# Head of a fused 8-core layer reordered: eight weight slots ahead of the far tokens, the far sums of squares between near projection tiles

## Chip, cores and metric

One Trainium2 chip, all 8 cores, each running the same program on its own tokens, without messages between cores. The metric is the device time in microseconds of the slowest core.

## What is computed

One layer of a hybrid backbone in float32: 1024 latent tokens and 128 context tokens of 1024 features.

```python
mod = silu(cond) @ ada_w + ada_b            # six rows of 1024: sh1, sc1, g1, sh2, sc2, g2
h = rmsnorm(x, norm1_g) * (1 + sc1) + sh1
z = h @ w_in                                # 1280 columns: 512 ssm, 256 pool, 512 conv
y_ssm = ssm_mixer(z[:, :512])               # two-way diagonal complex scan, then a gate
y_pool = pool_mixer(z[:, 512:768])          # windows 2, 4, 8, 16
y_conv = conv_mixer(z[:, 768:])             # a * sigmoid(g), 31 taps, LayerNorm, silu
x = x + g1 * (concat(y_ssm, y_pool, y_conv) @ w_out)
h2 = rmsnorm(x, norm2_g) * (1 + sc2) + sh2
x = x + g2 * ((silu(h2 @ ffn_w1) * (h2 @ ffn_w3)) @ ffn_w2)
out = rmsnorm(x, final_g)                   # and the final scan states of the context
```

## The kernel before

**Tokens.** Each core owns 128 latent and 16 context tokens. Because the scan runs through all tokens, it also computes the scan's chunk states of the other 896 latent tokens. There are three token sets, features on partitions: near `W` (own tokens with halos, and the context; 128x2688), far `A` (512 tokens, 128x4096) and far `B` (384 tokens, 128x3072). As float32 they are 1344, 2048 and 1536 KB.

**Streams.** Nearly all DMAs are issued by SyncE, in program order. The weights come as 67 chunks of 128x2048 (1024 KB) into a ring. `SLOT` gives the slot of each chunk; slots 0 to 3 are of their own (`RING`), slots 4 to 7 lie on the region of `wc` and were used for the feed-forward part only. `chunk(i)` waits, by `used`, for the last user of its slot. Chunks 0 to 7 are the first third of the modulation weights, 8 to 12 are `w_in` (8 to 10 near columns, 11 and 12 the ssm columns), 13 on the other modulation rows. Parameters `pv` are 297 KB, constants `kc` 651 KB, and the input and output matrices of the scan, `braw` and `cc`, 512 KB each.

**Engines in the head.** The order of work on each engine is written out by hand, with semaphores between them.
- GpSimd adds the positions (`pos_add`, lines 419 and 421), which `squares` and so everything on a token set waits for; builds `wc` from `cc` in four calls of `output_weights` (six 128x1152 instructions each, lines 445 to 451); does the pool windows (462 to 472), multiplies the convolution input with its gate (479) and spreads `bb` into `bblk` (486, 488).
- ScalarE squares a token set tile by tile (`squares(g)`, 853), TensorE sums the squares (`token_stats(g)`, 539), ScalarE takes the root (856), VectorE inverts and applies it (`scale_tokens`, 1076 and 1077), ScalarE applies the modulation (`h_out`, 872).
- TensorE multiplies the first modulation row (`ada`, 520), turns it (`mod_turn`, 529), projects the near set in six tiles (`z_win`, 580), and the far sets in eight (`z_ssm`, 569). Behind each of the first four far tiles it does two more `ada` chunks and turns four tiles of `wb` (`wb_turn`, 548).
- VectorE computes the powers of the scan's factors (1014 to 1055), then `bb` (1062 to 1067), then `wb` in four calls of `state_weights` (six 128x1024 instructions each, 1099 to 1105), between them `window` rows which copy near tiles out of PSUM (1089). Behind that come `dsel`, `sqr`, `edge` and `sgn` (1130 to 1142, mostly 128x32) and the 62 instructions of the convolution taps (1149, 1152), which need only the gated convolution input.

The taps are followed by the LayerNorm of the convolution on TensorE (657), the last far tiles, chunk states, tree, scan, output projection and feed-forward part. These are not touched.

Of the kernel before, what the change touches and what calls it, by code (L numbers as in the profile page):

```python
# [115 lines left out]
SLOT = [i % RING for i in range(AT_ADA2)] + [1 + i % 2 for i in range(KT)] + [(i + 1) % RING for i in range(KT + N_GLU + N_OUT)]  # L116
# [16 lines left out]
def build(nc, A, O):  # L133
# [67 lines left out]
    prm = at("prm", [P, 16, Q], R_T + 13312)  # L201
# [15 lines left out]
    rs = {"W": at("rsW", [P, TOKENS["W"]], R_Y + 2304), "A": at("rsA", [P, TOKENS["A"]], R_Z), "B": at("rsB", [P, TOKENS["B"]], R_Z + 2048)}  # L217
# [67 lines left out]
    def _(sp):  # L285
        def chunk(i):

            before = [j for j in range(i) if SLOT[j] == SLOT[i]]
            if before:
                sp.wait_ge(*used(before[-1]))  # L290
            elif SLOT[i] >= RING:
                sp.wait_ge(sem("y_done"), 4)
# [110 lines left out]
    def _(pool):  # L403
# [103 lines left out]
    def _(pe):  # L507
# [155 lines left out]
        for i in range(3):  # L663
            ada(i)
        token_stats(1)
        for i in range(3, N_ADA1):
            ada(i)
        pe.wait_ge(sem("consts_in"), 16)
        mod_turn(0, 5)
        for t in range(6):  # L670
            z_win(t)


        for n in range(8):
            z_ssm(n // 4, n % 4)
            if n == 0:
# [152 lines left out]
    def _(act):  # L829
# [16 lines left out]
        def squares(g):
# [28 lines left out]
        def z_out(g, m):  # L875
# [124 lines left out]
    def _(dve):  # L1000
# [58 lines left out]
        dve.wait_ge(sem("bc_in"), 32)  # L1059
        qre, qim = view(prm, 12 * Q, [[1, Q], [0, HD]]), view(prm, 13 * Q, [[1, Q], [0, HD]])  # L1060
        t = [view(wb_tmp[i], 0, [[HD, Q], [1, HD]]) for i in range(2)]
        step(TT(bb[:, 0, :, :], braw[:, 0, :, :], qre, ALU.mult))
        step(TT(t[0], braw[:, 1, :, :], qim, ALU.mult))
        step(TT(bb[:, 1, :, :], braw[:, 1, :, :], qre, ALU.mult))
        step(TT(t[1], braw[:, 0, :, :], qim, ALU.mult))
        TT(bb[:, 0, :, :], bb[:, 0, :, :], t[0], ALU.subtract).then_inc(sem("bb_made"), 1)
        TT(bb[:, 1, :, :], bb[:, 1, :, :], t[1], ALU.add).then_inc(sem("bb_made"), 1)
        dve.wait_ge(sem("bb_made"), 2)
# [362 lines left out]
```

## Time and profile before

| | |
|---|---|
| runs, us | 493.89, 524.89, 492.78; median 493.89 |
| profiled execution, span of the slowest core (7), us | 494.1 |
| the spans of all cores, us | 482.0 to 494.1 |
| medians of the two dies, us | 489.0 and 488.0, granted clock 0.852 both |
| busy: PE, DVE, ACT, POOL | 374.1 (76%), 259.5 (53%), 100.9 (20%), 145.6 us (29%) |
| HBM read | 81.78 MB, 173 GB/s over the span |

PE is TensorE, DVE VectorE, ACT ScalarE, POOL GpSimd, SP SyncE. The profiled execution has no time of its own besides its span, 0.2 us above the median of the runs. Its page shows one core; the busy shares are means over stages with different limits, so the head is read from the timelines. The granted clock is the share of TensorE's full 2.4 GHz; 0.5 is the low level of 1.2 GHz.

### The profile page before, as it was taken

Reading aid. Unit: us, or ns where it says so; the run is one execution under the profiler, and the core shown is the slowest. Engines: PE = TensorE matmul, PEld = TensorE weight load, DVE = VectorE, ACT = ScalarE, POOL = GpSimd, SP = SyncE. Lnnn points to the kernel's source line nnn. Section 1 sums busy time; section 2 is a strip of 40 time slices with the busy share of each in tenths; the row PEclk is TensorE's granted clock in tenths of the full one; section 3 lists DMA queues with packets and bytes.
Section 4 is the critical chain, followed back from the end, with each engine's and each line's share of the span. In section 5 each row is a group of like instructions: output and inputs, shape, how many; then the busy total and the mean of one; then the engine's idle time right before and its main releaser. Section 6 shows DMA issues by size and latency. Waiting matters only on the chain.

```text
span 494.1 us, 8485 instructions; the slowest of 8 cores (482.0 to 494.1 us)
## 1 busy us (share of the span) xinstructions
PE 374.1 (76%) x3202; PEld 289.0 (58%) x3202; DVE 259.5 (53%) x481; ACT 100.9 (20%) x212; POOL 145.6 (29%) x95
## 2 busy tenths in 40 slices
PE   0350758999999907999970068895599999999994
PEld 0110217944444504789850022795599999999993
DVE  2689883976999894199887980321300000000004
ACT  2310517124533100523220000231010000000004
POOL 0469201989999500069500000032200000000000
PEclk9995687888888856888895579998599999999998
DMA  8994069523544860074117999398168878888001
GB/s 213 329 335 163 1 189 318 217 86 148 218 156 157 155 52 0 34 77 119 40 48 70 111 343 354 149 299 324 60 210 272 276 267 260 267 263 316 2 1 48
DMA packets 30583, 85.79 MB, mean 174 GB/s; under 512 B 14672, under 2 KB 20304, under 8 KB 21584
## 3 DMA queue, kind: packets, MB, share of 16 engines
q1 hardware_dynamic: 30544, 85.26, 58.0%
q8 instruction: 26, 0.43, 0.4%
q14 instruction: 13, 0.11, 0.1%
HBM read 81.78 MB, written 3.47 MB: 173 GB/s over the span
## 4 chain that ended last, share of the span: by engine, by line
PE 48%; DVE 31%; DMA 10%; issue 6%; ACT 2%; SPq 2%; DVEq 1%; ACTq 0%
PE banks L794 18%; PE banks L805 8%; DMA ring<-in_weights 7%; PE banks L569 5%; PE banks L580 4%; PE banks L539 3%; DMA toep<-kb_dram 3%; DVE cacc L1152 2%; SPq L328 2%; PE banks L744 2%; DVE treeA L386 1%; DVE vfA L387 1%; DVE treeA L385 1%; PE banks L646 1%; DVE treeA L384 1%
## 5 line engine op out<-in xcount | busy, mean ns | idle before, releaser
L794 PE MATMUL banks<-h,ring 128*128 128x144 f32 x704 | 90.6, 291 | 6.9 <-DVE h L399 6.9
L794 PEld LDWEIGHTS banks<-h,ring 128*128 128x128 f32 x704 | 89.6, 195 | 7.0 <-issue 7.0
L1273 DVE TENSOR_TENSOR fT<-gs,banks 128x144 f32<-128x144 f32 x22 | 6.7, 304 | 118.8 <-ACT gs L992 118.8
L539 PE MATMUL banks<-sq,ones_d 128*128 128x336 f32 (+2 forms) x48 | 24.9, 665 | 40.4 <-ACT sq L853 40.2
L539 PEld LDWEIGHTS banks<-sq,ones_d 128*128 128x128 f32 x48 | 10.0, 241 | 54.9 <-issue 54.9
L805 PE MATMUL banks<-fT,ring 128*128 128x144 f32 x320 | 40.8, 286 | 0.0
L805 PEld LDWEIGHTS banks<-fT,ring 128*128 128x128 f32 x320 | 39.9, 190 | 0.0
L502 POOL TENSOR_SCALAR xg<-x,gsc 128x128 f32<-128x128 f32 (+1 forms) x16 | 7.2, 465 | 95.8 <-DVE x L1261 95.8
L569 PE MATMUL banks<-xA,ring 128*128 128x512 f32 x64 | 34.3, 699 | 0.0
L520 PE MATMUL banks<-ring,condT 128*32 128x512 f32 x192 | 26.4, 654 | 10.2 <-DMA ring<-in_weights 10.1
L992 ACT ACTIVATE gs<-banks 128x144 f32<-128x144 f32 x22 | 6.4, 292 | 110.3 <-PE banks L794 110.2
L569 PE MATMUL banks<-xB,ring 128*128 128x384 f32 x64 | 27.4, 594 | 0.0
L629 PE MATMUL banks<-toep,u8W 128*32 128x128 f32 x64 | 3.4, 385 | 29.5 <-DMA toep<-kb_dram 29.5
L569 PEld LDWEIGHTS banks<-xA,ring 128*128 128x128 f32 x64 | 14.0, 223 | 16.9 <-issue 16.9
L580 PE MATMUL banks<-xW,ring 128*128 128x208 f32 x96 | 21.8, 400 | 1.8 <-ACT xW L872 1.8
L580 PEld LDWEIGHTS banks<-xW,ring 128*128 128x128 f32 x96 | 20.4, 227 | 3.2 <-issue 3.1
L569 PEld LDWEIGHTS banks<-xB,ring 128*128 128x128 f32 x64 | 14.8, 235 | 10.3 <-issue 10.3
L629 PEld LDWEIGHTS banks<-toep,u8W 128*32 128x32 f32 x64 | 2.7, 156 | 29.8 <-issue 29.8
L520 PEld LDWEIGHTS banks<-ring,condT 128*32 128x32 f32 x192 | 5.1, 114 | 25.7 <-issue 25.6
L384 POOL TENSOR_TENSOR tree_far<-sgn,vfA 128x1024 f32<-128x1024 f32 (+3 forms) x4 | 5.7, 1414 | 46.7 <-ACT vfA L905 46.3
L1152 DVE SCALAR_TENSOR_TENSOR cacc<-va,pv,cacc 128x176 f32<-128x176 f32 x60 | 18.9, 400 | 0.0
L569 PE MATMUL banks<-xW,ring 128*128 128x256 f32 x64 | 17.4, 440 | 0.0
(235 smaller groups left out, 673.1 us busy)
## 6 DMA issues: line engine op xcount, KB each, us to landing
ring<-in_weights SPq DMA_DIRECT2D x67, 1024.0 KB, 6.7
xA<-in_x SPq DMA_DIRECT2D x1, 2048.0 KB, 19.2
toep<-kb_dram SPq DMA_DIRECT2D x16, 128.0 KB, 9.4
xB<-in_x SPq DMA_DIRECT2D x1, 1536.0 KB, 18.1
xW<-in_x SPq DMA_DIRECT2D x1, 1344.0 KB, 14.2
z_dramA<-zpA SPq DMA_DIRECT2D x4, 256.0 KB, 2.3
u8A<-z_dramA SPq DMA_DIRECT2D x8, 128.0 KB, 6.4
z_dramB<-zpB SPq DMA_DIRECT2D x4, 192.0 KB, 3.0
```

The lines of the kernel that those rows point to most:

```text
L328: sp.dma_start(view(toep, par * P, [[2 * P, NPAIR], [1, P]], 16 * s, 16), dview(kb_dram, par * 16 * rk + (CH - 1 - s) * HD, [[rk, 16], [32 ...
L384: eng.tensor_tensor(t1, li, at_(d == 1, True), ALU.mult)
L502: TS(xg[:, m, o:o + n], x1[:, m, o:o + n], gsc[:, 1, m, who:who + 1], None, ALU.mult).then_inc(sem("xg_made"), 1)
L520: last = mm(B[7][32 * q:32 * q + 32, :], condT[:, k, :], ring[SLOT[i]][:, 512 * q:512 * q + 512], start=(k == 0), stop=(k == KT - 1))
L539: mm(B[6][:, 0:n], ones_d[:, :], sq[k % 2][:, 0:n], start=(k == 0), stop=(k == KT - 1)).then_inc(sem("summed"), 1)
L569: last = mm(B[n % 2][:, 0:cols], w_tile(i, 8 * (m % 2) + k), view(xT[w], k * TOKENS[w] + (C_OWN if w == "W" else 0), dims), start=(k == 0) ...
L580: last = mm(B[t][:, 0:WIN], w_tile(i, 8 * (t % 2) + k), xT["W"][:, k, 0:WIN], start=(k == 0), stop=(k == KT - 1))
L744: last = mm(B[O_BANK[m % 4]][:, 0:TOK], w_tile(i, 8 * (m % 2) + k), rhs, start=(k == 4), stop=(k == 3))
L794: last = mm(B[f % 4][:, TOK * e:TOK * e + TOK], w_tile(i, KT * e + k), h2[:, k, :], start=(k == 0), stop=(k == KT - 1))
L805: last = mm(B[4 + m // 3][:, TOK * (m % 3):TOK * (m % 3) + TOK], w_tile(i, KT * e + m), fT[f % 4][:, :], start=(f == 0 and m % 3 == 0), st ...
L1152: tapped = STT(cacc[j][:, :], src, w, cacc[j][:, :], ALU.mult, ALU.add)
L1273: TT(fT[f % 4][:, :], gs[f % 4][:, :], B[f % 4][:, TOK:2 * TOK], ALU.mult).then_inc(sem("f_made"), 1)
```

## The change

The first eight weight chunks get eight slots, and SyncE issues them right behind the near tokens, with chunk 8, ahead of far set `A`; `B`, and `braw` and `cc`, come later still. TensorE does all eight `ada` chunks in one go and puts the sums of squares of `A` behind near tile 1 and those of `B` behind near tile 3. The `bb` rows of VectorE move, as `input_rows`, behind the scaling of all three token sets, and all four `state_weights` behind them. GpSimd does both far position adds first and all four `output_weights` after the gating; they now also wait for `bb_made`, since `prm` has moved into their region. The roots no longer wait for `bb_made`.

```diff
--- before.py
+++ after.py
-SLOT = [i % RING for i in range(AT_ADA2)] + [1 + i % 2 for i in range(KT)] + [(i + 1) % RING for i in range(KT + N_GLU + N_OUT)]
+SLOT = list(range(N_ADA1)) + [i % RING for i in range(N_WIN)] + [1 + i % 2 for i in range(KT)] + [(i + 1) % RING for i in range(KT + N_GLU + N_OUT)]
...
-    prm = at("prm", [P, 16, Q], R_T + 13312)
+    prm = at("prm", [P, 16, Q], R_WC + 4 * CHUNK * 4)
...
+            if SLOT[i] >= RING and AT_FFN <= i < AT_FFN + FRING:
+                sp.wait_ge(sem("y_done"), 4)
+            elif before:
                 sp.wait_ge(*used(before[-1]))
-            elif SLOT[i] >= RING:
-                sp.wait_ge(sem("y_done"), 4)
             sp.dma_start(ring[SLOT[i]][:, :], dview(A["weights"], i * P * CHUNK, [[CHUNK, P], [1, CHUNK]])).then_inc(arrived(i)[0], 16)
...
-        sp.dma_start(view(braw, 0, [[1, 2 * Q * HD]]), dview(A["bc"], 0, [[4 * Q * HD, P], [1, 2 * Q * HD]])).then_inc(sem("bc_in"), 16)
-        sp.dma_start(view(cc, 0, [[1, 2 * Q * HD]]), dview(A["bc"], 2 * Q * HD, [[4 * Q * HD, P], [1, 2 * Q * HD]])).then_inc(sem("bc_in"), 16)
         sp.dma_start(kc[:, :], A["consts"]).then_inc(sem("consts_in"), 16)
         def chunks(*order):
             for i in order:
                 chunk(i)
 
         x_in("W")
+        chunks(*range(AT_WIN + 1))
         x_in("A")
-        chunks(*range(AT_WIN + 2))
+        chunks(AT_WIN + 1, AT_WIN + 2)
         x_in("B")
-        chunks(*range(AT_WIN + 2, AT_ADA2 + 2))
+        sp.dma_start(view(braw, 0, [[1, 2 * Q * HD]]), dview(A["bc"], 0, [[4 * Q * HD, P], [1, 2 * Q * HD]])).then_inc(sem("b_in"), 16)
+        sp.dma_start(view(cc, 0, [[1, 2 * Q * HD]]), dview(A["bc"], 2 * Q * HD, [[4 * Q * HD, P], [1, 2 * Q * HD]])).then_inc(sem("c_in"), 16)
+        chunks(*range(AT_WIN + 3, AT_ADA2 + 2))
...
-        pool.wait_ge(sem("powers"), 1)
-        pool.wait_ge(sem("bc_in"), 32)
-        pool.wait_ge(sem("cc_sign"), 1)
+        pool.wait_ge(sem("xB_in"), 16)
+        pos_add("B", 0, 2 * (FAR - FAR_A), 2 + 2 * FAR_A)
+
...
-        output_weights(0)
-        pool.wait_ge(sem("xB_in"), 16)
-        pos_add("B", 0, 2 * (FAR - FAR_A), 2 + 2 * FAR_A)
...
-        for n in range(1, 4):
+        pool.wait_ge(sem("powers"), 1)
+        pool.wait_ge(sem("cc_sign"), 1)
+        pool.wait_ge(sem("bb_made"), 2)
+        for n in range(4):
             output_weights(n)
...
-        for i in range(3):
-            ada(i)
-        token_stats(1)
-        for i in range(3, N_ADA1):
+        for i in range(N_ADA1):
             ada(i)
         pe.wait_ge(sem("consts_in"), 16)
         mod_turn(0, 5)
         for t in range(6):
             z_win(t)
+            if t in (1, 3):
+                token_stats((t + 1) // 2)
 
...
-            act.wait_ge(sem("bb_made"), 2)
+            if g == 2:
+                act.wait_ge(sem("mod_turned"), 1)
...
         squares(0)
-        squares(1)
         mod_row(0)
         h_out(0)
+        squares(1)
+        squares(2)
         h_out(1)
+        act.wait_ge(sem("c_in"), 16)
+        A_(cc[:, 1, :, :], cc[:, 1, :, :], ACT.Copy, scale=-1.0).then_inc(sem("cc_sign"), 1)
 
         for j in range(2):
             act.wait_ge(sem("win_done"), 4 + 2 * j)
             A_(sig[:, j, :], B[3 + 2 * j][:, 0:WIN], ACT.Sigmoid).then_inc(sem("sig"), 1)
-        squares(2)
         for n in range(8):
             z_out(n // 4, n % 4)
             if n < 4:
...
+        def input_rows():
+
+            dve.wait_ge(sem("b_in"), 16)
...
-        state_weights(0)
-        scale_tokens(1)
...
-        state_weights(1)
+        scale_tokens(1)
         window(2, va[:, 0, :])
+        scale_tokens(2)
         window(4, va[:, 1, :])
-        state_weights(2)
-        scale_tokens(2)
-        state_weights(3)
+        input_rows()
+        for n in range(4):
+            state_weights(n)
```

On SyncE, what was issued first. `ring_45` to `ring_48` are slots 0 to 3, `ring_154` to `ring_157` slots 4 to 7. Before:

```order
L331 DMA pv<-in_params 128x594
L332 DMA braw<-in_bc 128x1024
L333 DMA cc<-in_bc 128x1024
L334 DMA kc<-in_consts 128x1302
L297 DMA xW<-in_x 128x2688
L297 DMA xA<-in_x 128x4096
L293 DMA ring_45<-in_weights 128x2048
L293 DMA ring_46<-in_weights 128x2048
L293 DMA ring_47<-in_weights 128x2048
L293 DMA ring_48<-in_weights 128x2048
L293 DMA ring_45<-in_weights 128x2048
...
```

and after the change:

```order
L331 DMA pv<-in_params 128x594
L332 DMA kc<-in_consts 128x1302
L297 DMA xW<-in_x 128x2688
L293 DMA ring_45<-in_weights 128x2048
...
L293 DMA ring_157<-in_weights 128x2048
L293 DMA ring_45<-in_weights 128x2048
L297 DMA xA<-in_x 128x4096
L293 DMA ring_46<-in_weights 128x2048
L293 DMA ring_47<-in_weights 128x2048
L297 DMA xB<-in_x 128x3072
L342 DMA braw<-in_bc 128x1024
L343 DMA cc<-in_bc 128x1024
```

The four new slots stand between the near tokens and `xA`; `braw` and `cc` went from the front to behind `xB`.

On VectorE, in the head, before: `bb` ahead of the first scaling, `state_weights(0)` (1099) behind it, then the scaling of `A`.

```order
L1066 TENSOR_TENSOR bb<-bb,wb_tmp_95 128x512
L1067 TENSOR_TENSOR bb<-bb,wb_tmp_96 128x512
L1076 RECIPROCAL rsW<-rsW 128x336
L1077 TENSOR_TENSOR xW<-xW,rsW 128x2688
L1099 TENSOR_TENSOR wb<-powr,bb 128x1024
...
L1105 TENSOR_TENSOR wb<-wb,wb_tmp_96 128x1024
L1076 RECIPROCAL rsA<-rsA 128x512
L1077 TENSOR_TENSOR xA<-xA,rsA 128x4096
L1082 TENSOR_TENSOR modc<-banks,pv 128x4x4x2
```

After the change, from the end of the powers, and below "..." behind the near projection's modulation (lines 1062 to 1067 are `input_rows`):

```order
L1053 TENSOR_TENSOR powi<-wb_tmp_95,wb_tmp_96 128x128
L1076 RECIPROCAL rsW<-rsW 128x336
L1077 TENSOR_TENSOR xW<-xW,rsW 128x2688
L1082 TENSOR_TENSOR modc<-banks,pv 128x4x4x2
...
L1076 RECIPROCAL rsA<-rsA 128x512
L1077 TENSOR_TENSOR xA<-xA,rsA 128x4096
L1089 TENSOR_TENSOR va<-banks,kc 128x208
L1076 RECIPROCAL rsB<-rsB 128x384
L1077 TENSOR_TENSOR xB<-xB,rsB 128x3072
L1089 TENSOR_TENSOR va<-banks,kc 128x208
L1062 TENSOR_TENSOR bb<-braw,prm 128x512
...
L1067 TENSOR_TENSOR bb<-bb,wb_tmp_96 128x512
L1099 TENSOR_TENSOR wb<-powr,bb 128x1024
```

`bb` and every `state_weights` have moved behind the scaling of `B`.

On GpSimd, before:

```order
L419 TENSOR_TENSOR xA<-xA,kc 128x2048
L421 TENSOR_TENSOR xA<-xA,kc 128x2048
L445 TENSOR_TENSOR wc<-powr,cc 128x1152
L446 TENSOR_TENSOR wc_tmp_111<-powi,cc 128x1152
L447 TENSOR_TENSOR wc<-powr,cc 128x1152
L448 TENSOR_TENSOR wc_tmp_112<-powi,cc 128x1152
L450 TENSOR_TENSOR wc<-wc,wc_tmp_111 128x1152
L451 TENSOR_TENSOR wc<-wc,wc_tmp_112 128x1152
L419 TENSOR_TENSOR xB<-xB,kc 128x1536
L421 TENSOR_TENSOR xB<-xB,kc 128x1536
```

and after the change:

```order
L420 TENSOR_TENSOR xA<-xA,kc 128x2048
L422 TENSOR_TENSOR xA<-xA,kc 128x2048
L420 TENSOR_TENSOR xB<-xB,kc 128x1536
L422 TENSOR_TENSOR xB<-xB,kc 128x1536
L459 TENSOR_TENSOR psw<-pu 128x207
...
L469 TENSOR_TENSOR pmx<-pmx,pu 64x176
L476 TENSOR_TENSOR va<-va,sig 128x208 x2
L446 TENSOR_TENSOR wc<-powr,cc 128x1152
L447 TENSOR_TENSOR wc_tmp_111<-powi,cc 128x1152
L448 TENSOR_TENSOR wc<-powr,cc 128x1152
```

The first `output_weights` has moved from between the two far position adds to behind the gating (476), where all four now stand in a row.

## Rows read from the trace of the kernel before

**Rows 1.** Chain that ended last, in order of time: start us, us, what.

```profile
76.29 21.78 PE banks L580 x96
...
188.54 1.51 PE banks L657 x4
...
204.76 4.57 PE banks L618 x128
```

**Rows 2.** Waits, 0 to 210 us: engine, line, waited for: total, times, longest.

```profile
ACT L856 <- DVE bb L1067: 22.3, 1, 22.3
...
PE banks L657 <- DVEq L1155: 15.6, 1, 15.6
```

**Rows 3.** Two stretches: busy of each engine, granted clock, DMA share, GB/s.

```profile
0.00:32.33 32.33, 9.65 (x33) 4.22 (x34) 18.48 (x44) 9.43 (x18) 12.90 (x14) 1.00 0.92 289
32.33:42.00 9.67, 1.06 (x8) 0.15 (x8) 8.26 (x13) 0.00 (x0) 6.11 (x3) 0.72 0.97 330
```

**Rows 4.** DMA issues: count, KB each, median us to landing.

```profile
ring<-in_weights SPq DMA_DIRECT2D x67, 1024.0 KB, 6.7
xA<-in_x SPq DMA_DIRECT2D x1, 2048.0 KB, 19.2
```

**Rows 5.** TensorE timeline: start us, us, line, what [idle before].

```profile
32.33 1.06 PE L520 MATMUL banks<-ring,condT 128*32 128x512 f32 x8 [1.68 <-DMA ring<-in_weights]
52.67 10.04 PE L539 MATMUL banks<-sq,ones_d 128*128 128x512 f32 x16 [19.28 <-ACT sq L853]
...
70.65 1.93 PE L520 MATMUL banks<-ring,condT 128*32 128x512 f32 x8 [4.36 <-DMA ring<-in_weights]
...
106.30 7.18 PE L539 MATMUL banks<-sq,ones_d 128*128 128x384 f32 x16
...
158.56 6.48 PE L569 MATMUL banks<-xB,ring 128*128 128x384 f32 x16
```

**Rows 6.** GpSimd timeline, position adds and `output_weights`.

```profile
23.00 3.62 POOL L419 TENSOR_TENSOR xA<-xA,kc 128x2048 f32<-128x2048 f32 x1 [1.39 <-DMA xA<-in_x]
26.58 4.53 POOL L421 TENSOR_TENSOR xA<-xA,kc 128x2048 f32<-128x2048 f32 x1
...
134.45 3.23 POOL L446 TENSOR_TENSOR wc_tmp<-powi,cc 128x1152 f32<-128x1152 f32 x1
...
151.82 2.26 POOL L446 TENSOR_TENSOR wc_tmp<-powi,cc 128x1152 f32<-128x1152 f32 x1
...
165.97 2.20 POOL L488 COPY bblk<-bb 64x1024 f32<-64x1024 f32 x2
```

**Rows 7.** VectorE timeline, 35 to 169 us.

```profile
35.78 0.69 DVE L1062 TENSOR_TENSOR bb<-braw,prm 128x512 f32<-128x512 f32 x1 [0.27 <-DVE powi L1055]
...
57.41 1.22 DVE L1099 TENSOR_TENSOR wb<-powr,bb 128x1024 f32<-128x1024 f32 x1
...
68.13 4.43 DVE L1077 TENSOR_TENSOR xA<-xA,rsA 128x4096 f32<-128x4096 f32 x1
...
84.74 0.38 DVE L1089 TENSOR_TENSOR pu<-banks,kc 128x208 f32<-128x208 f32 x1 [2.44 <-PE banks L580]
...
115.60 2.55 DVE L1076 RECIPROCAL rsB<-rsB 128x384 f32<-128x384 f32 x1 [6.80 <-ACT rsB L856]
...
121.97 3.27 DVE L1099 TENSOR_TENSOR wb<-powr,bb 128x1024 f32<-128x1024 f32 x1
...
138.69 3.27 DVE L1105 TENSOR_TENSOR wb<-wb,wb_tmp 128x1024 f32<-128x1024 f32 x1
...
149.85 2.06 DVE L1138 TENSOR_TENSOR edge<-sqr 128x32 f32<-128x32 f32 x1
...
164.30 0.19 DVE L1137 TENSOR_TENSOR edge<-sqr 128x32 f32<-128x32 f32 x1
...
168.85 0.64 DVE L1149 TENSOR_SCALAR cacc<-va,pv 128x176 f32<-128x176 f32 x2
```

More of the change, by code:

```diff
@@ L216, in build @@
     zp = {w: [at(f"zp{w}{i}", [P, CH, CHUNKS[w]], R_Z + (2048 if w != "W" else 1088) * i) for i in range(4 if w == "W" else 2)] for w in SETS}
-    rs = {"W": at("rsW", [P, TOKENS["W"]], R_Y + 2304), "A": at("rsA", [P, TOKENS["A"]], R_Z), "B": at("rsB", [P, TOKENS["B"]], R_Z + 2048)}
+    rs = {"W": at("rsW", [P, TOKENS["W"]], R_Y + 2304), "A": at("rsA", [P, TOKENS["A"]], R_Y), "B": at("rsB", [P, TOKENS["B"]], R_Y + 4256)}
     tree = {"A": [at(f"treeA{e}", [P, 2, NPAIR, CHUNKS["A"] // 2], R_T + 8192 + 4096 * e) for e in range(2)],
@@ L288, in chunk @@
             before = [j for j in range(i) if SLOT[j] == SLOT[i]]
-            if before:
+            if SLOT[i] >= RING and AT_FFN <= i < AT_FFN + FRING:
+                sp.wait_ge(sem("y_done"), 4)
+            elif before:
                 sp.wait_ge(*used(before[-1]))
-            elif SLOT[i] >= RING:
-                sp.wait_ge(sem("y_done"), 4)
             sp.dma_start(ring[SLOT[i]][:, :], dview(A["weights"], i * P * CHUNK, [[CHUNK, P], [1, CHUNK]])).then_inc(arrived(i)[0], 16)
@@ L679, in _ @@
                 pe.wait_ge(sem("sig"), 2)
-                token_stats(2)
             if n < 4:
@@ L841, in _ @@
         A_(p_(9), p_(7), ACT.Sin).then_inc(sem("polar"), 1)
-        act.wait_ge(sem("bc_in"), 32)
-        A_(cc[:, 1, :, :], cc[:, 1, :, :], ACT.Copy, scale=-1.0).then_inc(sem("cc_sign"), 1)
         act.wait_ge(sem("ones"), 3)
@@ L879, in z_out @@
             if n < 2:
-                act.wait_ge(sem("scaled"), n + 2)
+                act.wait_ge(sem("bb_made"), 2)
             elif g == 2:
@@ L1056, in _ @@
         dve.sem_inc(sem("powers"), 1)
[L1059 to L1068, printed above, removed]
+        def input_rows():
+            dve.wait_ge(sem("b_in"), 16)
+            qre, qim = view(prm, 12 * Q, [[1, Q], [0, HD]]), view(prm, 13 * Q, [[1, Q], [0, HD]])
+            t = [view(wb_tmp[i], 0, [[HD, Q], [1, HD]]) for i in range(2)]
+            step(TT(bb[:, 0, :, :], braw[:, 0, :, :], qre, ALU.mult))
+            step(TT(t[0], braw[:, 1, :, :], qim, ALU.mult))
+            step(TT(bb[:, 1, :, :], braw[:, 1, :, :], qre, ALU.mult))
+            step(TT(t[1], braw[:, 0, :, :], qim, ALU.mult))
+            TT(bb[:, 0, :, :], bb[:, 0, :, :], t[0], ALU.subtract).then_inc(sem("bb_made"), 1)
+            TT(bb[:, 1, :, :], bb[:, 1, :, :], t[1], ALU.add).then_inc(sem("bb_made"), 1)
+            dve.wait_ge(sem("bb_made"), 2)
         def scale_tokens(g):
```

## Prediction

> **What bounds the kernel now.** I read the chain of waits first, in order of time, then the timelines of VectorE, GpSimd and TensorE over the first 190 us. The chain changes engine several times: it is on TensorE from 76.29 us (near projection), on VectorE for the taps, and at 188.54 us it goes from the last tap back to TensorE [rows 1]. From there to the end nothing is touched by the change, so the question is when the taps end. They begin at 168.85 us and 62 instructions take them to 188.5 us; TensorE stands before them for 15.6 us [rows 1, 2, 7].
>
> What decides when the taps begin is how VectorE and GpSimd get on with each other. In the VectorE timeline the first `state_weights` rows take 1.22 us each while GpSimd is idle, from 57.41 us; the last six, beside GpSimd's `output_weights`, are spread from 121.97 to 141.96 us, 3.34 us apiece [rows 7]. GpSimd's own rows take 2.26 us where VectorE has only tiny work and about 3.2 us beside `state_weights` [rows 6]. So they take turns: one instruction of each costs about the sum of the two. A 128x32 row of VectorE lasts 2.06 us beside GpSimd and 0.19 us once GpSimd is in a memset [rows 7].
>
> **The weight stream, sooner.** Data come in roughly in the order of issue. In the first 32.33 us the queue moved 289 GB/s, 9.3 MB, and at that moment the third weight chunk was in, whose bytes and those ahead of it are 9.1 MB; from there on I take 335 GB/s (330 in the next stretch) [rows 3, 4, 5]. After the change parameters, constants, the near tokens and eight chunks are 10.7 MB: 1.6 MB more than 9.1, 4.8 us, so chunk 7 is in at 37.1 us. Its four column groups take 1.06 or, at the low clock, 1.93 us [rows 5], so the first modulation row is complete at about 38.8 us. It is complete at 72.58 us now (70.65 + 1.93), and the near projection starts 3.7 us behind it. It should start at 42.5 us, 34 us sooner. Everything VectorE needs for that is out of the way: the root no longer waits for `bb_made` (22.3 us of waiting now [rows 2]), and the powers lose the two rows blocked by GpSimd's position add on far set A.
>
> **What is given back at once.** The far tokens now queue behind nine chunks: set A is complete at 13.8 MB, 4.7 MB behind the 9.1, so at 46.4 us. GpSimd adds positions in 3.62 + 4.53 us [rows 6], until 54.5 us. TensorE has done near tiles 0 and 1 by 51 us (8.45 us from the start of the projection to the window row of tile 1 [rows 1, 7]) and waits some 4 us. The sums of squares of A then take 10.0 us, their first part at the low clock as now [rows 5]: 65.2 us. Near tiles 2 and 3 take 6.7 us (the last four tiles take 98.07 - 84.7 = 13.4 us [rows 1, 7]), the sums of B 7.2 us [rows 5], the root 0.6 us: 79.9 us. VectorE then has the reciprocal (2.55 us), the product with the far tokens of B (3/4 of the 4.43 us of A: 3.3 us), a window row of 0.38 us, and the six `bb` rows at 0.69 + 0.1 us, which are now behind all this [rows 7]: 91 us. Two gating rows of GpSimd fall into it, half a microsecond. I call this point T0: 91.5 us. Nothing of `state_weights` and nothing of `output_weights` has been done there. Before, at the same time, `state_weights(0)` and a row or two of `state_weights(1)` were done, and so was `output_weights(0)`.
>
> **What is left at T0, and it collides in full.** `output_weights` waits for `bb_made`, so both engines start together: VectorE with 4 x 6 rows, GpSimd with 4 x 6. Of the `state_weights` rows of now only the last six meet `output_weights`. VectorE's first row goes at 1.2 us, the other 23 at 3.34 us: 78.0 us. GpSimd's last row holds up the next for 2.6 us. Then come `dsel`, `sqr`, `edge` and `sgn`, 21 tiny rows which take 26.9 us now (141.96 to 168.85) because GpSimd is still at work beside them. They are freed of it: 21 x 0.3 = 6.3 us (0.19 us and a gap, seven of them during GpSimd's memset from 164.0 to 165.8 us), plus some 1.7 us for GpSimd's two copies of `bblk` [rows 6, 7]. The taps begin at 91.5 + 78.0 + 2.6 + 6.3 + 1.7 = 180.1 us, 11.3 us later than at 168.85.
>
> **Is it on the path?** TensorE's `wb_turn` waits for each part of `state_weights`. The last is complete at 169.5 us; the turns take 2.6 us, the fifth and sixth far tiles 6.5 us each [rows 5], so TensorE is at the taps' wait by 187 us, even with cold stretches by 191 us. The taps end at 199.7 us. VectorE sets the end, with 9 to 12 us in hand for TensorE. SyncE's moved transfers cost nothing: braw and cc (512 KB each) are in at 58 to 60 us for use at 86 us; chunk 8 waits for the first used ring slot, at about 26 us, while seven chunks are still in flight. The chunk load of slots 4 to 7 in the feed-forward part waits for `y_done` as before, and the removed activation table load is off the path. The time is 494.1 + 11.3 = 505.4 us against the span of the profiled execution; the median of the runs is 0.2 us below that span, so I say **505 us**.
>
> **The bounds.** T0 is not in the trace. If set A is in early enough that TensorE neither waits nor goes cold, T0 falls by 4 + 1.2 us to 86 us; if the 3.7 us of modulation and the cold pieces come twice, it is 95 us. The price of a pair is 3.2 us at the least (GpSimd's 3.23 us beside `state_weights(3)` [rows 6]) and 3.48 us at the most (1.22 + 2.26): 78.0 us becomes 75 to 81 us. Worst with worst: 497 to 512 us.
>
> By the Trainium skill, "SBUF — State Buffer", section "Who interferes with whom", VectorE instructions with two SBUF inputs and GpSimd instructions that read SBUF want one port pair, and whoever issues first has it for the whole instruction. The trace agrees, with 3.34 us a pair against 1.22 and 2.26 us alone, and so does the memset that blocks nobody, since it only writes. By that page's rule a pair would be 3.48 us, and the sum 508 us. By the same rule it is the order of issue that decides, so the turns need not alternate, which is the second rival.
>
> **Rivals.**
> - **No lasting collision, faster.** If `state_weights` ran at its free pace, it would be complete at 91.5 + 24 x 1.2 = 120 us, the taps would begin near 146 us, and TensorE would set the pace: first far tile at 86 us, then four rounds of far tiles, 53.3 us in all (158.56 - 98.07 less the 7.2 of the sums of B), four more tiles of 6.5 us: 166 us against 204.76 us now [rows 1, 5], so 456 us. For it: the first part of the head really does gain 34 us, and this work is spread over engines that had idle time. Against it: every row where the two engines met. It decides if a pair costs under 2.5 us. A half of that (some overlap) gives 480 us. Together 0.11.
> - **One engine wins the port.** If GpSimd or VectorE took several turns in a row, the sum of both stays (24 x 1.22 + 24 x 2.3 us): with GpSimd first `output_weights` is complete at 148 us, `state_weights` at 177 us, the taps begin at 184 us, 509 us; with VectorE first the tiny rows meet GpSimd, and the taps end at about 196 us, 502 us. This moves the forecast little; it is in the range.
> - **T0 early, no change.** Set A is complete two or more us sooner than computed, or its sums don't start at the low clock: T0 at 86 to 89 us, 500 to 503.5 us. For it: my timetable of the stream hangs on one completion (32.33 us) and on mean rates, and 2 us there decide the sign against two per cent. 0.27.
> - **The stream isn't sooner.** If the eight slots didn't fill ahead (a wait on SyncE), the near projection would start late as now, T0 would be about 120 us and the time 530 us. Against it: SyncE has no wait ahead of chunk 8. 0.02.
>
> **How the numbers follow.** The forecast, 503.9 to 512 us, has 0.60 with the port variants; T0 early 0.27, which is within 2% (484 to 503.8 us); faster 0.11; far slower 0.02. Two per cent is about what a measurement of this kernel tells from no change. The range runs from 496 to 512 us and leaves out the two outer cases and a little of their neighbours. Slower by over 2%: 0.60; within: 0.28; faster: 0.12.
>
> **What would show it.** Near projection at 42 to 43 us; sums of A from 55 us with a wait of TensorE for the squares in front; the last `bb` row at 90 to 93 us; then 24 rows of `state_weights` of 3.3 us, ending near 170 us, with GpSimd's 24 rows beside them; the tiny rows at 0.3 us; taps from about 180 us. I am wrong if the rows of `state_weights` are mostly under 2 us, if T0 is below 86 us, or if TensorE and not VectorE is last at the taps.

## The result, and the profile after

| | before | after |
|---|---|---|
| runs, us | 494.36 median (492.78 to 524.89, 4 runs) | 507.02 median (505.34 to 508.18, 4 runs) |
| ratio, 95% interval | | 1.0266 [1.0232, 1.0300] |
| span of the slowest core in the profile, us | 494.1 (core 7) | 506.2 (core 3) |
| taps begin, over the eight cores, us | 164.1 to 168.9, mean 166.7 | 179.3 to 182.0, mean 180.5 |
| mean span of the eight cores, us | 488.0 | 502.0 |

The changed kernel is slower by 2.7%. The taps begin 13.9 us later on the mean core and the span is 14.1 us longer, so the whole loss is there when the taps begin. The slowest cores differ by 12.1 us, since core 7 of before had the latest taps of its run.

In some executions one or more pairs of neighbouring cores show a lower granted clock (0.77 to 0.85) and spans mostly 20 to 30 us longer than those of the other cores; what brings this about stays open, a run without it is called undisturbed below, and all ratios are of undisturbed runs, so without the 524.89 us above.

The near projection and the far work in the timeline of TensorE (start us, us, line, what, idle before in brackets). The near projection starts at 45.38 instead of 76.29 us [rows 1], the first far tile at 86.42 us. Then TensorE waits for `wb` four times, and at last for the taps.

```profile
33.53 1.06 PE L520 MATMUL banks<-ring,condT 128*32 128x512 f32 x8 [2.43 <-DMA ring<-in_weights]
...
39.74 1.94 PE L520 MATMUL banks<-ring,condT 128*32 128x512 f32 x8 [1.24 <-DMA ring<-in_weights]
...
45.38 7.68 PE L580 MATMUL banks<-xW,ring 128*128 128x208 f32 x32 [1.76 <-ACT xW L868]
58.40 9.65 PE L539 MATMUL banks<-sq,ones_d 128*128 128x512 f32 x16 [5.33 <-ACT sq L848]
67.89 5.79 PE L580 MATMUL banks<-xW,ring 128*128 128x208 f32 x32
73.51 6.39 PE L539 MATMUL banks<-sq,ones_d 128*128 128x384 f32 x16
...
86.42 7.11 PE L569 MATMUL banks<-xA,ring 128*128 128x512 f32 x16 [0.89 <-ACT xA L868]
...
109.68 3.87 PE L548 MATMUL banks<-kc,wb 128*128 128x128 f32 x16 [14.30 <-DVE wb L1105]
...
180.44 5.41 PE L569 MATMUL banks<-xB,ring 128*128 128x384 f32 x16
200.57 1.51 PE L657 MATMUL banks<-cacc,ones_c 128*128 128x176 f32 x4 [14.72 <-DVEq L1154]
```

VectorE (answers to [rows 7]). `bb` is done at 91.9 us, and from 93.15 us on every `state_weights` row takes about 3.3 us, where [rows 7] had 1.22 us for the rows from 57.41 us on. The taps begin at 180.90 us.

```profile
86.96 0.68 DVE L1062 TENSOR_TENSOR bb<-braw,prm 128x512 f32<-128x512 f32 x1
...
91.22 0.68 DVE L1067 TENSOR_TENSOR bb<-bb,wb_tmp 128x512 f32<-128x512 f32 x1
92.01 1.23 DVE L1099 TENSOR_TENSOR wb<-powr,bb 128x1024 f32<-128x1024 f32 x1
93.15 3.28 DVE L1100 TENSOR_TENSOR wb_tmp<-powi,bb 128x1024 f32<-128x1024 f32 x1
...
165.60 3.63 DVE L1105 TENSOR_TENSOR wb<-wb,wb_tmp 128x1024 f32<-128x1024 f32 x1
169.40 2.59 DVE L1129 TENSOR_TENSOR dsel<-kc,pv 32x256 f32<-32x256 f32 x1 [0.17 <-DVE wb L1105]
...
176.22 0.19 DVE L1138 TENSOR_TENSOR sqr<-edge 128x32 f32<-128x32 f32 x1
...
180.90 0.64 DVE L1148 TENSOR_SCALAR cacc<-va,pv 128x176 f32<-128x176 f32 x2
181.46 18.86 DVE L1151 SCALAR_TENSOR_TENSOR cacc<-va,pv,cacc 128x176 f32<-128x176 f32 x60
```

GpSimd (answers to [rows 6]): set A is added at 49.40 instead of 23.00 us, and all four `output_weights` stand beside `state_weights`, row for row.

```profile
49.40 3.63 POOL L420 TENSOR_TENSOR xA<-xA,kc 128x2048 f32<-128x2048 f32 x1 [30.77 <-DMA xA<-in_x]
...
92.05 3.31 POOL L446 TENSOR_TENSOR wc<-powr,cc 128x1152 f32<-128x1152 f32 x1 [1.30 <-DVE bb L1067]
95.32 3.22 POOL L447 TENSOR_TENSOR wc_tmp<-powi,cc 128x1152 f32<-128x1152 f32 x1
...
168.10 3.61 POOL L452 TENSOR_TENSOR wc<-wc,wc_tmp 128x1152 f32<-128x1152 f32 x1
171.89 1.81 POOL L486 MEMSET bblk<- 128x2048 f32 x1 [0.18 <-POOL wc L452]
```

The waits of the first 210 us (waited for: total, times, longest). The 22.3 us of the root on `bb` [rows 2] are gone; 35.5 us of TensorE on `wb` have come, and the one before the taps is 14.7 us where it was 15.6.

```profile
PE banks L548 <- DVE wb L1105: 35.5, 4, 14.3
POOL xA L420 <- DMA xA<-in_x: 30.8, 1, 30.8
...
PE banks L657 <- DVEq L1154: 14.7, 1, 14.7
```

### The profile page after: what moved, and what is told of

The parts are those of the page before. It is cut to its first block, busy times and chain, and to the rows that moved or that the text cites. A ratio compares the mean times of both kernels' runs of the same rounds, so it can differ in the third digit from the quotient of the medians.

```text
span 506.2 us, 8479 instructions; the slowest of 8 cores (497.8 to 506.2 us)
## 1 busy us (share of the span) xinstructions
PE 362.3 (72%) x3202; PEld 282.0 (56%) x3202; DVE 253.8 (50%) x481; ACT 101.2 (20%) x212; POOL 152.6 (30%) x95
## 4 chain that ended last, share of the span: by engine, by line
PE 40%; DVE 32%; DMA 15%; issue 6%; ACT 2%; POOL 2%; SPq 2%; DVEq 1%; ACTq 0%; POOLq 0%
PE banks L792 18%; PE banks L803 8%; DMA ring<-in_weights 5%; DMA xA<-in_x 4%; PE banks L539 4%; DVE wb L1105 3%; DVE wb_tmp L1102 3%; DVE wb_tmp L1100 3%; DVE wb L1101 3%; DMA toep<-kb_dram 2%; DMA xW<-in_x 2%; DVE wb L1104 2%; DVE wb L1099 2%; SPq L328 2%; DVE cacc L1151 2%
## 5 line engine op out<-in xcount | busy, mean ns | idle before, releaser
L548 PE MATMUL banks<-kc,wb 128*128 128x128 f32 x64 | 15.5, 424 | 35.5 <-DVE wb L1105 35.5
L539 PE MATMUL banks<-sq,ones_d 128*128 128x336 f32 (+2 forms) x48 | 22.6, 610 | 23.9 <-ACT sq L848 23.6
L548 PEld LDWEIGHTS banks<-kc,wb 128*128 128x128 f32 x64 | 12.0, 220 | 41.0 <-issue 40.4
L569 PE MATMUL banks<-xA,ring 128*128 128x512 f32 x64 | 29.2, 610 | 0.9 <-ACT xA L868 0.9
L569 PE MATMUL banks<-xB,ring 128*128 128x384 f32 x64 | 24.2, 536 | 0.0
L569 PEld LDWEIGHTS banks<-xA,ring 128*128 128x128 f32 x64 | 12.7, 205 | 15.1 <-issue 15.1
L580 PE MATMUL banks<-xW,ring 128*128 128x208 f32 x96 | 19.3, 362 | 1.8 <-ACT xW L868 1.8
L580 PEld LDWEIGHTS banks<-xW,ring 128*128 128x128 f32 x96 | 17.7, 202 | 3.9 <-issue 3.6
L890 ACT ACTIVATE wb<-banks 128x512 f32<-128x512 f32 x16 | 9.6, 598 | 46.7 <-PE banks L548 46.7
```

Of the source, the lines that this page charges most:

```text
L539: mm(B[6][:, 0:n], ones_d[:, :], sq[k % 2][:, 0:n], start=(k == 0), stop=(k == KT - 1)).then_inc(sem("summed"), 1)
L548: last = nc.tensor.transpose(B[4 + c % 2][:, P * i:P * i + P], wb[:, r, q0 + i, :], ident)
L569: last = mm(B[n % 2][:, 0:cols], w_tile(i, 8 * (m % 2) + k), view(xT[w], k * TOKENS[w] + (C_OWN if w == "W" else 0), dims), start=(k == 0) ...
L580: last = mm(B[t][:, 0:WIN], w_tile(i, 8 * (t % 2) + k), xT["W"][:, k, 0:WIN], start=(k == 0), stop=(k == KT - 1))
```

## Experiments

The question was which part of the change costs the time: the collision of the two engines, the wait of TensorE on `wb`, or the sums of squares between near tiles; and then what the sooner near projection is worth without the collision. Experiments 1 to 8 ran on one chip in two sessions (the kernel before took 493.58 us beside 1 to 4 and 494.01 us beside 5 to 8), experiment 9 on a second chip (491.92 us) and experiment 10 on a third (495.95 us). Each ratio is to the kernel before in the same session.

**1. Half of `output_weights`.** The last two calls are left out and their part of `wc` is set to zeros, so the scan's outputs are not those of the reference.

```diff
-        for n in range(4):
+        for n in range(2):
             output_weights(n)
+        for n in range(2, 4):
+            for r in range(2):
+                nc.gpsimd.memset(view(wc, (r * Q + 8 * n) * NC, [[1, 8 * NC]]), 0.0).then_inc(sem("wc_made"), 2)
+        pool.wait_ge(sem("wc_made"), 16)
```

> The changed kernel, in which GpSimd leaves out the last two of the four output_weights calls (12 of 24 rows) and fills their part of wc with zeros instead; the scan outputs are not computed rightly. Port theory (VectorE and GpSimd take turns at 3.3 us a pair): after 12 pairs the other 12 rows of state_weights take 1.2 us each, so state_weights ends at about 145 us instead of 169 us, the taps begin near 153 us instead of 181 us and end at 172 us; TensorE, whose turns and far tiles follow state_weights, is then about as late as the taps (172 to 175 us against 200 us), so the time falls by 25 to 28 us, to 479 to 482 us. The memsets only write and should hold VectorE up little. Rival, TensorE's own pace behind wb_turn with its cold stretches sets the end: the time falls by less than 12 us. Rival, the start (far tokens late) is the cause and the rows behind it are not last: no change, 506 us.

Measured: 483.45 us median of all five runs (479.77 to 498.87), 481.59 us of the three undisturbed ones, ratio to before 0.9759 [0.9708, 0.9811]. The taps begin at 155.23 us (core 4), 25.7 us sooner than in the changed kernel, and the time falls by as much (507.02 to 481.59 us). Eleven rows at 3.3 less 1.2 us make 23.1 us of it; the stretch from the last row to the taps is 2.3 us shorter. VectorE's timeline at the moment at which GpSimd goes over to its memsets (131.45 us):

```profile
128.96 3.46 DVE L1103 TENSOR_TENSOR wb<-powr,bb 128x1024 f32<-128x1024 f32 x1
132.34 1.21 DVE L1104 TENSOR_TENSOR wb_tmp<-powi,bb 128x1024 f32<-128x1024 f32 x1
133.47 1.21 DVE L1105 TENSOR_TENSOR wb<-powr,bb 128x1024 f32<-128x1024 f32 x1
...
155.23 0.64 DVE L1152 TENSOR_SCALAR cacc<-va,pv 128x176 f32<-128x176 f32 x2
```

The collision is the price, and it ends with the last instruction of GpSimd that reads; a memset of the same engine does not slow VectorE.

**2. `output_weights` behind all of `state_weights`.** Nothing is left out; only the order of the two engines' work changes.

```diff
         pool.wait_ge(sem("bb_made"), 2)
+        pool.wait_ge(sem("wb_made"), 8)
         for n in range(4):
```

> The changed kernel, with output_weights of GpSimd waiting until all state_weights of VectorE are done; nothing is left out. Port theory: state_weights runs free, 24 x 1.2 us, and ends at about 121 us instead of 169 us; but then dsel, sqr, edge and sgn (21 small rows) wait for one GpSimd row each, 2.3 us, until about 167 us, and the first taps still meet the rest of output_weights and bblk until about 182 us. The taps end at 190 to 199 us against 200 us: 495 to 506 us, since the sum of both engines' port time is the same and only small rows hide under it. Rival, the pair is dear in itself (a switching cost that serial work would not pay): taps end at 175 us or sooner, time below 485 us. Rival, TensorE's waiting for state_weights is what costs: the waits for wb vanish (35 us now) and the time falls by over 20 us.

Measured: 504.94 us median (504.18 to 506.0, 4 runs), ratio 1.0234 [1.0197, 1.0271]. `state_weights` runs at 1.22 us a row and ends at 120.0 us, 49 us sooner. TensorE's turns of `wb` wait 3.9 us in all instead of 35.5, and the time moves by 2 us: TensorE then waits 44.0 us before the taps, where it waited 14.7. So those 35.5 us of waiting cost nothing. The 21 tiny rows and the taps now meet GpSimd instead:

```profile
118.81 1.22 DVE L1106 TENSOR_TENSOR wb<-wb,wb_tmp 128x1024 f32<-128x1024 f32 x1
120.20 2.51 DVE L1130 TENSOR_TENSOR dsel<-kc,pv 32x256 f32<-32x256 f32 x1 [0.17 <-DVE wb L1106]
...
141.59 2.10 DVE L1139 TENSOR_TENSOR sqr<-edge 128x32 f32<-128x32 f32 x1
...
170.16 2.56 DVE L1149 TENSOR_SCALAR cacc<-va,pv 128x176 f32<-128x176 f32 x2
172.65 25.18 DVE L1152 SCALAR_TENSOR_TENSOR cacc<-va,pv,cacc 128x176 f32<-128x176 f32 x60
```

The taps end at 197.8 instead of 200.3 us. Which engine goes first hardly matters; how much of their work falls between `bb` and the taps does.

**3. Both far sums behind the six near tiles.**

```diff
         for t in range(6):
             z_win(t)
-            if t in (1, 3):
-                token_stats((t + 1) // 2)
+        token_stats(1)
+        token_stats(2)
```

> The changed kernel with one part of the change undone: the sums of squares of A and B both stand behind all six near tiles. Port theory with T0 set by the chain far tokens, sums, root, scaling of B, bb: TensorE no longer waits 5.3 us for the squares of A but the same work stands in front of the root of B, which comes about 1.5 us sooner; scaling of A ends at 80 us and then holds up that of B, so state_weights starts about 1 us sooner. Time 505 to 506.5 us, a change of 0 to -2 us. Rival, the placing between near tiles is what costs (waits and cold clock): 5 us or more are gained.

Measured: 507.05 us median (506.2 to 507.44, 4 runs), ratio 1.0273 [1.0237, 1.0309]. Over the eight cores the first `state_weights` row is at 91.4 us on the mean, where it was at 91.6, and single cores of either kernel lie up to 2.7 us apart. The place of the sums, the third part of the change, moves nothing that can be measured.

**4. VectorE's early work put back.** The eight slots stay. `braw` and `cc` are first in the stream again, `bb` stands behind the near scaling, `state_weights(0)` behind the second window row.

```diff
         scale_tokens(0)
+        input_rows()
         modulation(0, 5)
...
         window(1, pu[:, 1, :])
+        state_weights(0)
         scale_tokens(1)
...
-        input_rows()
-        for n in range(4):
+        for n in range(1, 4):
             state_weights(n)
```

> The changed kernel with the move of VectorE's part undone as far as it goes: braw and cc are issued first again, bb is computed behind the scaling of the near tokens and state_weights(0) behind window row 1; output_weights stays as changed. The stream is 1 MB later, 3 us. Port theory: output_weights starts at 92 to 95 us as before, state_weights has only 18 rows left from about 90 us and ends near 150 us; the small rows then meet the last 6 rows of output_weights, which ends near 168 us; the taps begin at 170 to 175 us instead of 181 us, time 496 to 501 us. Rival, GpSimd alone sets the end (its 24 rows and bblk): same as that within a few us. Rival, the start of the near projection sets the end: 3 us slower, 510 us.

Measured: 496.81 us median (495.47 to 526.44, 10 runs), ratio 1.0064 [1.0039, 1.0089]. The taps begin at 170.2 us on the mean core, 10.3 us sooner (171.64 us on core 5, the slowest). Three quarters of the loss, 10.2 of 13.4 us, were where `bb` and the first `state_weights` were put. The near projection still starts 27 us sooner than before (48.96 us), and the kernel is not faster than before.

**5. The tiny rows early too.** On the kernel of experiment 4, `dsel`, `sqr`, `edge` and `sgn` stand right behind `bb`, where GpSimd is idle.

```diff
         scale_tokens(0)
         input_rows()
+        small_rows()
         modulation(0, 5)
```

> The kernel of e4 (VectorE's bb and first state_weights early) in which dsel, sqr, edge and sgn, 21 small rows, stand right behind bb, where VectorE waited 6.1 us for the modulation; the taps follow state_weights(3) directly. Port theory: the small rows take 6.3 us there, unblocked; the taps then start at about 143 us beside the last 9 rows of output_weights and get through one row at a time until 167 us, then free: they end at 183 to 186 us instead of 191 us. Time 488 to 492 us against 497 us. Rival, GpSimd's last row and bblk are what the taps' end hangs on, whatever stands in front: 495 to 497 us.

Measured: 490.62 to 493.54 us in five undisturbed runs of ten, ratio 0.9984 [0.9954, 1.0015]; their median, 492.26 us, lies a little above the expected range. The rows take 0.19 us each there, and the taps begin at 139.88 us (core 5). But now the taps meet GpSimd, which reads until 168.8 us:

```profile
139.88 4.26 DVE L1151 TENSOR_SCALAR cacc<-va,pv 128x176 f32<-128x176 f32 x2 [0.18 <-DVE wb L1105]
144.07 38.09 DVE L1154 SCALAR_TENSOR_TENSOR cacc<-va,pv,cacc 128x176 f32<-128x176 f32 x60
```

They take 38.09 instead of 18.87 us. On core 5, of 31.8 us at the beginning of the taps 8.9 are left at their end; on the mean core, of 29.8 us 7.0. The time falls by 4.4 us (496.69 to 492.26 us, undisturbed runs); where the rest goes behind the taps stays open.

**6. `output_weights` split.** On experiment 5: calls 0 and 1 right behind the position add of B, 2 and 3 behind the taps. The gating moves ahead of the pool windows with it, and ScalarE turns the sign of `cc` before its first squares.

```diff
+        for n in range(2):
+            output_weights(n)
...
-        for n in range(4):
+        pool.wait_ge(sem("taps"), 2)
+        for n in range(2, 4):
             output_weights(n)
```

> The kernel of e5 with two of the four output_weights moved into GpSimd's idle time behind the position add of B (71 to 92 us there), then gating and pool windows, and the other two behind the taps. Port theory: state_weights ends near 130 us, the taps run free at 0.31 us a row and end near 150 us, 40 us sooner; but the last two output_weights then end near 180 us, and the loads of u for set A, which wait for them, land at about 190 us. The chunk states of A start at 190 to 196 us against 206 us in e4: 482 to 488 us. Rival, no collision cost: the taps end no sooner than 170 us and the time stays above 490 us.

Measured: one undisturbed run of six, 485.62 us. The taps are over at 151.1 us, 31 us sooner than in experiment 5, and only some 6 of these arrive, as was expected: the transfers of `u8A`, the chunk states' input, wait for the last `output_weights` row, which ends at 179.9 us. TensorE's next work, on core 5:

```profile
161.35 6.47 PE L573 MATMUL banks<-xB,ring 128*128 128x384 f32 x16
192.94 9.93 PE L622 MATMUL banks<-u8A,wb 128*64 128x64 f32 x256 [25.12 <-DMA u8A<-z_dramA]
```

**7. The LayerNorm behind the last far tiles.** On experiment 5: TensorE and ScalarE do the last two far tiles before they wait for the taps.

```diff
-            if n == 5:
-                pe.wait_ge(sem("taps"), 2)
-                channel_mean(cacc, "conv_mean")
-            if n == 6:
-                pe.wait_ge(sem("dev_sq"), 2)
-                channel_mean(lnq, "conv_var")
+        pe.wait_ge(sem("taps"), 2)
+        channel_mean(cacc, "conv_mean")
+        pe.wait_ge(sem("dev_sq"), 2)
+        channel_mean(lnq, "conv_var")
```

> The kernel of e5 with the convolution's LayerNorm behind the last far tiles on TensorE and ScalarE, so that tiles 6 and 7 of the far sets don't wait for the taps. They take 14 us of TensorE's wait (33 us in e4). The tree of A on VectorE follows the taps by about 8 us instead of 20 us: 474 to 480 us. This would show that the end of the taps sets the time only through that order. Rival, what follows the taps on VectorE is bound otherwise (the port again, with GpSimd's tree): under 5 us are gained.

Measured: one undisturbed run of four, 486.21 us; the range was missed by 6 us. From the end of the taps to tree A it is 15.8 us (182.1 to 197.9 us, core 5) where it was 21.6 us in experiment 5: two tiles of 7.85 and 6.47 us left this stretch, and only 5.8 us were gained. The two tiles had been covering the LayerNorm, which now stands alone, its ScalarE rows ahead of the evacuations of the chunk states:

```profile
184.85 1.51 PE L657 MATMUL banks<-lnq,ones_c 128*128 128x176 f32 x4 [1.28 <-ACT lnq L939]
186.30 3.74 PE L618 MATMUL banks<-u8A,wb 128*64 128x64 f32 x64
193.41 7.96 PE L618 MATMUL banks<-u8A,wb 128*64 128x64 f32 x192 [3.37 <-ACT vfA L899]
```

**8. Both.** Experiment 7, with `output_weights` split as in 6, but calls 2 and 3 without the wait for the taps.

```diff
-        pool.wait_ge(sem("taps"), 2)
         for n in range(2, 4):
             output_weights(n)
```

> The kernel of e7 with two output_weights in GpSimd's idle time behind the position add of B, and the other two behind the pool windows without waiting for the taps. Port theory: 24 us of idle port time are used and 10 us of pool rows come into the crowd, so the taps end 3 to 8 us sooner than in e7: 468 to 476 us, faster than the kernel before. Rival, the port is not short any more after e5: same as e7.

Measured: 479.69 and 481.4 us in two undisturbed runs of four, ratio 0.9738 [0.9697, 0.9779]; the range was missed by 3.7 and 5.4 us, and it is still faster than both kernels. The median of all four is 492.46 us. Part of the gain is experiment 7's order, which the kernel before could have as well; that was not run, so how much the sooner near projection is worth by itself stays open.

**9. The LayerNorm on VectorE ahead of GpSimd's copies.** On experiment 6, whose VectorE had stood idle for GpSimd's last copy.

```diff
+        dve.wait_ge(sem("ln_root"), 1)
+        step(nc.vector.reciprocal(lnr[:, :], lnr[:, :]))
...
         dve.wait_ge(sem("bblk"), 2)
         dve.wait_ge(sem("wc_made"), 16)
...
-        dve.wait_ge(sem("ln_root"), 1)
-        step(nc.vector.reciprocal(lnr[:, :], lnr[:, :]))
```

> Kernel e6 (small rows early, output_weights(0) and (1) behind position add B, the other two behind the taps) with one move on VectorE: the reciprocal of the convolution LayerNorm and its two multiplications stand ahead of the wait for GpSimd's two copies of bblk, no longer behind it. Theory (the port is no longer what e6 loses by; it is this wait): in e6 VectorE stood idle from 155.2 to 184.4 us on core 5 for GpSimd's last copy, ScalarE then waited 25.1 us for the scaled rows, and TensorE's chunk states of A 25.1 us; tree A began at 199.4 us. Now the LayerNorm is done by about 168 us, the chunk states of A start near 171 us and tree A right behind the copies and the six short rows, at 186 to 188 us, 12 us sooner: tree on GpSimd from about 186 instead of 203.7 us. Against e6's one undisturbed run of 485.6 us: 472 to 477 us. Rival (the two trees, both reading operands on VectorE and GpSimd at once, or TensorE's near tiles are what is last): at most 4 us of it arrive, 481 to 486 us.

Measured: 485.54 us median (484.02 to 507.1, 6 runs, before there 491.92), ratio 0.9863 [0.9834, 0.9892]. My theory fell: the LayerNorm is done at 170 us as it should be, and TensorE's chunk states start at 193.97 us all the same. The time lies in the range of the rival, but not for its reason, since no tree begins sooner. The waits of SyncE's queue name the cause:

```profile
SPq L309 <- POOL wc L452: 37.5, 1, 37.5
```

Line 309 is the wait for all of `wc` ahead of the transfers of `u8A`, whose region `cc` and `wc_tmp` occupy until then. They are issued at 181.08 us, 0.1 us behind the last `output_weights` row, and TensorE has them 12.9 us later. So `output_weights` has a second deadline besides the port: in experiments 6 and 9 the chunk states start 13 us behind its end. The expectation of experiment 6 had named this wait and placed the chunk states by it (190 to 196 us, measured 192.94); the theory of experiment 9 left it out. Against experiment 6 nothing is gained: its one undisturbed run has a ratio of 0.983 (485.62 to 494.01 us).

**10. Chunk states of A ahead of the LayerNorm.** On experiment 8, on TensorE and ScalarE; on VectorE the reciprocal and its product go behind tree A.

```diff
+        for c in range(8):
+            chunk_states("A", c)
         pe.wait_ge(sem("taps"), 2)
         channel_mean(cacc, "conv_mean")
```

> Kernel e8 with the chunk states of A, on TensorE and in ScalarE's evacuations, ahead of the convolution LayerNorm, and the LayerNorm's reciprocal and product on VectorE behind tree A, its last ScalarE rows behind the states of B. Theory, after the ninth kernel: what holds the chunk states is SyncE's wait for the last output_weights ahead of the u8A transfers, 164.2 us in e8, and they are in at about 176 us; in e8 the chunk states then wait for the taps (178.8) and for the LayerNorm on ScalarE, and tree A begins at 194.7 us. Now TensorE should do them from 171 to 178 us on, beside the taps, and tree A on VectorE begins right behind the taps and six short rows, at 182 to 186 us, 9 to 12 us sooner. GpSimd's tree begins while the taps still run and slows them by 1 to 3 us; the rest behind the states of B costs another 2 to 4. Against e8's 479.7 and 481.4 us: 470 to 476 us. Rival (TensorE's near tiles, or the two trees together, are last anyway): 477 to 482 us.

Measured: no undisturbed run in eight, 503.83 us median, so the time can't be compared. On the cores of the profiled run that are not in the slow pair the spans are 471.6 to 478.4 us; the two undisturbed runs of experiment 8, on another chip, have 471.2 to 479.8. That is no gain that shows, as the rival had it; whether for its reason stays open. The chunk states do run sooner, but VectorE gets the mean later, and its six short rows then meet GpSimd's tree:

```profile
175.70 10.33 PE L621 MATMUL banks<-u8A,wb 128*64 128x64 f32 x256 [9.05 <-DMA u8A<-z_dramA]
```

```profile
187.08 0.59 DVE L1161 TENSOR_TENSOR cacc<-cacc,banks 128x176 f32<-128x176 f32 x2 [8.38 <-PE banks L660]
...
193.43 2.52 DVE L1171 TENSOR_TENSOR hops<-sqr,kc 128x224 f32<-128x224 f32 x1
...
198.70 2.47 DVE L385 TENSOR_TENSOR treeA<-sgn,vfA 128x1024 f32<-128x1024 f32 x1 [0.24 <-DVE edge L1173]
```

## Why the prediction was right, and where it was not

The mechanism was right: the near projection is 30.9 us sooner, `bb` and all of `state_weights` and `output_weights` collide behind it, VectorE sets the end. The forecast was 505 us, 507.0 was measured.

| step | predicted | measured |
|---|---|---|
| chunk 7 in | 37.1 | 39.7 |
| near projection | 42.5 | 45.4 |
| set A in | 46.4 | 49.4 |
| sums of A done | 65.2 | 68.0 |
| TensorE's wait ahead of them | about 4 | 5.3 |
| T0 | 91.5 | 92.0 |
| 24 pairs | 78.0 | 77.2 |
| from there to the taps | 10.6 | 11.7 |
| taps begin | 180.1 | 180.9 |
| TensorE at the taps' wait | 187 | 185.9 |

**The step that failed is the timetable of the stream**, by a wrong sum of bytes. In the kernel before, the transfers up to and with the third weight chunk are `pv`, `braw`, `cc`, `kc`, `xW`, `xA` and three chunks: 297 + 512 + 512 + 651 + 1344 + 2048 + 3072 KB, which is 8.64 MB and not the 9.1 MB of the prediction. So chunk 7 lies 2.10 MB behind that point, not 1.6, and set A 5.24 MB, not 4.7. At the prediction's own 335 GB/s they would be in at 38.6 and 48.0 us instead of 37.1 and 46.4. The rest of the delay lies ahead of that point. The changed kernel has the same 8.64 MB with its sixth chunk (number 5), and that one is in at 33.53 us, 1.2 us behind the 32.33 us of before: the first 32.33 us ran at 280 GB/s, where they ran at 289 [rows 3]. Why is not known.

The order of issue holds in both kernels. The queue had moved more than the bytes up to the awaited transfer: 0.7 MB more at 32.33 us before (9.34 MB), 0.8 MB more at chunk 7 (290 GB/s to 39.7 us, 11.51 MB, against 10.74 MB) and at set A (298 GB/s to 49.2 us, 14.66 MB, against 13.88 MB) after. This surplus did not grow, so it doesn't explain the delay.

The views by stretch (busy of PE, PEld, DVE, ACT, POOL, then granted clock, DMA share, GB/s):

```profile
0.00:32.33 32.33, 11.55 (x56) 4.42 (x56) 17.34 (x54) 10.74 (x19) 4.79 (x12) 1.00 0.92 280
0.00:39.70 39.70, 14.55 (x72) 4.84 (x72) 18.58 (x54) 10.74 (x19) 4.79 (x12) 0.94 0.94 290
0.00:49.20 49.20, 21.39 (x95) 8.62 (x96) 21.25 (x64) 14.79 (x28) 4.79 (x12) 0.86 0.95 298
```

**What hid it**: TensorE's pieces between were shorter than taken from [rows 1, 5]. The sums of A took 9.65 us instead of 10.0, near tiles 2 and 3 5.79 instead of 6.7, the sums of B 6.39 instead of 7.2: 2.1 us in all. With both, T0 was off by 0.5 us, and that nearness is luck: two misses of 2 to 3 us with opposite signs. One of them alone is as large as what separated "slower" from "no change" in the third rival.

**The collision** was sized within 1 us: (77.2 - 1.2) / 23 = 3.30 us a pair against 3.34 taken from [rows 7]. The Trainium skill, "SBUF — State Buffer", section "Who interferes with whom", says that whoever issues first has the shared pair for the whole instruction and the other fully blocks; worked out from that, a pair would cost the sum of both. The prediction put this estimate at 3.48 us with 2.26 us for every GpSimd row, but two of the six rows of a call take 2.6 us alone (experiment 6, VectorE idle), so the sum is some 3.6 us. The measured pair lies below both. Two more of its statements agree here: writes alone do not block (experiment 1, 1.21 us a row beside the memsets), and a 128x32 row waits out a whole row of GpSimd (experiment 2, 2.10 instead of 0.19 us).

**The rivals.** "No lasting collision" is out: 23 of 24 rows are over 2.7 us. "One engine wins the port" did not happen by itself, turns alternate; made to happen in experiment 2 it gave 504.9 us, where 502 was computed. "T0 early" and "the stream isn't sooner" are out by T0 and by the near projection. That VectorE and not TensorE is last was argued from 9 to 12 us in hand; it had 14.7. Experiments 1 and 2 show it: 25.7 us off the beginning of the taps came off the time, and 31.6 us off the waits for `wb` did not.

**What the time was based on.** The taps began 0.8 us later than summed, so the span is 506.2 instead of 505.4 us. The prediction then put the runs' median 0.2 us below the span; it lies 0.8 us above, since the time of an execution is longer than the span of its slowest core (507.79 against 506.2 us in the profiled one). These two are the rest between 505 and 507. The loss itself was put too small, 11.3 us where the mean core lost 13.9 at the taps, because core 7, from which the sum went, had the latest taps before.

## What to carry to other kernels

Before moving work of VectorE or GpSimd to a later place, list what the other of the two does there. Here a `tensor_tensor` row of each cost nearly the sum of both, whichever engine went first, and tiny rows paid most; copies and `tensor_scalar` rows of VectorE were held up too (2.23 and 2.10 us in experiment 2, 0.18 and 0.26 us free), while the reciprocal of 128x384 took 2.55 us beside `output_weights` [rows 7] and 2.55 us with GpSimd idle. Bringing the start of a stage forward by 30 us is worth nothing as long as another engine's queue, here 80 us of GpSimd's colliding rows, still ends at the same time; find that deadline first, and also what else waits for the same buffers (here SyncE for `wc`). A gain at the last wait also uncovers what that wait was hiding: in experiment 7 14.3 us of tiles left the path and 5.8 us were gained. Add up the bytes of a timetable transfer by transfer: half a megabyte missed was 1.5 us here.

## What the runs showed of the hardware

- When a transfer's completion is seen, the queue has moved more than the bytes issued up to it: 0.7 MB more in the kernel before, 0.8 MB in the changed one, 2.1 to 2.4 us at 335 GB/s.
- The first far tile ran at a granted clock of 1.00, the 2.4 GHz level, and took 7.11 us, in the stretch from 86.4 to 93.5 us; TensorE had waited 5.3 us up to 58.4 us, and 0.9 us right ahead of it. Before, the same tile, right behind 21.8 us of near projection without a wait, took 8.58 us at 0.81. The sums of B ran at 1.00 too (6.39 us; 7.18 us at 0.81 before), and so did near tiles 2 and 3. That the waits are what keeps the clock up was not tested.

```profile
86.40:93.50 7.10, 7.08 (x20) 2.99 (x23) 6.58 (x10) 2.26 (x4) 3.61 (x3) 1.00 0.41 149
```
